# Asking for every second weight unit of an MLP from ScalarE's queue

### Which function is being tuned?

```python
def squared_relu_mlp(h, w_up, w_down):
    return jnp.square(jax.nn.relu(h @ w_up)) @ w_down

def sublayer(x, c_act, w_ada, b_ada, g_pre, g_post, fn):
    shift, scale, gate = jnp.split(c_act @ w_ada + b_ada, 3, axis=-1)
    h = rmsnorm(x, g_pre) * (1 + scale[:, None, :]) + shift[:, None, :]
    return x + gate[:, None, :] * rmsnorm(fn(h), g_post)
...
        x = sublayer(x, c_act, ada_w[i, 0], ada_b[i, 0], norm_pre[i, 0], norm_post[i, 0], mixer)
        mlp = functools.partial(squared_relu_mlp, w_up=mlp_up[i], w_down=mlp_down[i])
        x = sublayer(x, c_act, ada_w[i, 1], ada_b[i, 1], norm_pre[i, 1], norm_post[i, 1], mlp)
```

### Which lines change?

From the unit that takes the slot of unit ("up", 8), units with an odd place in the order are asked for by ScalarE's queue, unless they are `ada` units or among the last four; SP skips them. ScalarE asks for them within its loop over the units of the MLP, ahead of the work on each unit x, for all places below AT[x] - 2 + 14, and waits as SP did until the unit that held the slot has been read.

```diff
+ACT_LAG = 2
+ACT_FROM = AT["up", 8] + RAW
+
+
+def issued_by_act(u):
+
+    return u >= ACT_FROM and u % 2 == 1 and ORDER[u] not in QUARTERED and ORDER[u][0] != "ada"
...
         for u, x in enumerate(ORDER):
+            if issued_by_act(u):
+                continue
             if u >= RAW:
                 read(sp, ORDER[u - RAW])
...
+        asked = [ACT_FROM]
+
+        def ask_up_to(end):
+
+            for u in range(asked[0], min(end, len(ORDER))):
+                if issued_by_act(u):
+                    read(act, ORDER[u - RAW])
+                    act.dma_start(raw[:, u % RAW, :], units[ORDER[u][0]][ORDER[u][1]]).then_inc(raw_full[u % RAW], 16)
+            asked[0] = max(asked[0], end)
+
         hidden_out(0)
         for step in STEPS[1:]:
             kind, c = step
             for i in range(4):
                 x = (kind, 4 * c + i)
+                ask_up_to(AT[x] - ACT_LAG + RAW)
                 if x in QUARTERED:
```

### What did one profiled run look like?

The page is one execution under the profiler, slowest core; times in us unless marked ns, Lnnn a source line. Parts: engine busy times, 40 slices in busy tenths (PEclk is TensorE's granted clock), DMA queues, the critical chain, the costliest instruction groups (busy, mean ns, idle before and its releaser), DMA issues.

```text
span 851.9 us, 6692 instructions; the slowest of 8 cores (846.2 to 852.6 us)
## 1 busy us (share of the span) xinstructions
PE 663.3 (78%) x2448; PEld 401.3 (47%) x2448; DVE 583.7 (69%) x501; ACT 314.5 (37%) x335; POOL 31.3 (4%) x31
## 2 busy tenths in 40 slices
PE   6458699997899999596697758658659887777875
PEld 2123334387666784132364435335436544554453
DVE  5789766766386783227787776676677676767587
ACT  3320120121211220005355344354445556556476
POOL 1092000000000000000000000000000000000001
PEclk9859689998999999898898888889789999999998
DMA  9999999999999999999999999999999999999992
GB/s 279 343 344 340 335 318 335 347 342 340 326 336 346 345 336 336 345 346 340 332 347 343 342 335 340 341 344 333 338 343 343 340 333 341 347 342 332 340 282 79
DMA packets 40757, 281.02 MB, mean 330 GB/s; under 512 B 4563, under 2 KB 4691, under 8 KB 7126
## 3 DMA queue, kind: packets, MB, share of 16 engines
q1 hardware_dynamic: 40640, 280.08, 97.2%
q10 hardware_dynamic: 86, 0.53, 0.2%
HBM read 280.07 MB, written 0.52 MB: 329 GB/s over the span
## 4 chain that ended last, share of the span: by engine, by line
DMA 56%; PE 19%; DVE 15%; SPq 5%; ACT 4%; issue 2%; DVEq 0%; ACTq 0%
DMA raw<-w_dn 31%; DMA raw<-w_ada 10%; DMA raw<-w_up 9%; DVE acc L598 9%; PE ps L887 6%; SPq L299 4%; DMA raw<-w_uk 4%; DVE split L779 3%; ACT split L479 2%; PE ps L946 2%; PE ps L883 2%; DMA raw<-w_uq 2%; PE ps L858 2%; PE ps L892 1%; PE ps L982 1%
## 5 line engine op out<-in xcount | busy, mean ns | idle before, releaser
L779 DVE TENSOR_TENSOR split<-raw,split 128x2048 fp32r<-128x2048 f32 x107 | 244.6, 2291 | 118.7 <-ACT split L479 118.4
L598 DVE SCALAR_TENSOR_TENSOR acc<-raw,csil,acc 128x1024 f32<-128x1024 f32 x180 | 233.6, 1298 | 63.5 <-DMA raw<-w_ada 54.8
L479 ACT ACTIVATE split<-raw 128x2048 fp32r<-128x2048 f32 x107 | 204.2, 1912 | 179.3 <-DMA raw<-w_up 121.6
L1055 PE MATMUL ps<-split,h_parts 128*128 128x512 f32 x192 | 91.3, 475 | 73.3 <-DVE split L779 70.4
L1055 PE MATMUL ps<-split,small 128*128 128x512 f32 x252 | 103.0, 409 | 35.4 <-DVE split L779 35.2
L1056 PE MATMUL ps<-split,small 128*128 128x512 f32 x252 | 98.6, 391 | 0.0
L1055 PEld LDWEIGHTS ps<-split,h_parts 128*128 128x128 f32 x192 | 43.4, 226 | 104.5 <-issue 63.3
L1056 PE MATMUL ps<-split,h_parts 128*128 128x512 f32 x192 | 86.3, 450 | 0.0
L1055 PEld LDWEIGHTS ps<-split,small 128*128 128x128 f32 x252 | 47.2, 187 | 62.2 <-issue 53.7
L887 PE MATMUL ps<-raw,feat 128*128 128x512 f32 x128 | 65.6, 659 | 0.0
L1073 PE MATMUL ps<-raw,feat 128*64 128x512 f32 x128 | 58.4, 598 | 0.0
(11 more groups left out here) (150 smaller groups left out, 620.4 us busy)
## 6 DMA issues: line engine op xcount, KB each, us to landing
raw<-w_ada SPq DMA_DIRECT2D x96, 1024.0 KB, 31.3
raw<-w_up SPq DMA_DIRECT2D x64, 1024.0 KB, 33.7
raw<-w_dn SPq DMA_DIRECT2D x60, 1024.0 KB, 33.6
raw<-w_wo SPq DMA_DIRECT2D x16, 1024.0 KB, 29.1
raw<-w_uq SPq DMA_DIRECT2D x6, 1024.0 KB, 20.8
feat<-xt SPq DMA_DIRECT2D x4, 1024.0 KB, 17.1
raw<-w_cq SPq DMA_DIRECT2D x4, 1024.0 KB, 28.8
raw<-w_ckv SPq DMA_DIRECT2D x4, 1024.0 KB, 30.1
```

The source lines that it names most:

```text
L479: A(parts_of(x)[0], src, ACT.Copy).then_inc(hi_done, 1)
L598: op_ = V.scalar_tensor_tensor(out=to, in0=src[:, k], scalar=csil[:, 0, row:row + 1], in1=to, op0=ALU.mult, op1=ALU.add)
L779: V.tensor_tensor(low, src, high.bitcast(F32), ALU.subtract).then_inc(lo_done, 1)
L1055: M(o, st, low[:, cols], start=first, stop=False)
```

### What were the times without the change?

| what | value |
|---|---|
| time, median of 3 runs (range) | 854.28 us (854.01 to 862.66) |
| the profiled execution's own time | 854.75 us |
| its span on the core shown | 851.9 us on the page; 846.2 to 852.6 us over the cores |
| read from HBM, mean rate | 280.07 MB, 330 GB/s over the span |
| busy: TensorE, VectorE, ScalarE | 78%, 69%, 37% of the span |
| chain that ended last, by engine | DMA 56%, TensorE 19%, VectorE 15% |

### What happened to the run time?

The edit cost 0.87% of the run time.

The changed kernel takes 863.72 us (median of 13 runs, 860.56 to 866.93); the kernel before, run beside it, takes 856.08 us (13 runs, 852.07 to 862.66). The ratio is 1.0087, with a 95% interval of 1.0068 to 1.0106: slower by 7.6 us. (A ratio compares the runs of two kernels taken side by side, and need not be the exact quotient of the two medians.) The profiled execution took 863.79 us, and its cores spanned 853.0 to 862.0 us.

A forecast was written before the change was run, and what follows sets the result against it. The prediction took the stream of weights, about 3.08 us per 1 MB unit, to bound the kernel. It summed 854.3 - 1 (faster stream) + 1 (later or out-of-order units at the end) to about 854 us, range 847 to 865 us.

The forecast's parts named there:

- The kernel is bound by its stream of weights, and a second queue does not speed it up: MLP: weights stream at 338 to 344 GB/s, DMA busy 0.99 to 1.00; two queues gain at best 4 us.
- A request holds ScalarE for about 0.5 us, off the path: MLP: ScalarE's 50 requests cost about 25 us, spread over 340 us in which it has idle time.
- The way to the slower side that was named: MLP: requests hold ScalarE 3 us each, making it the limit, about 878 us; slower by over 1% had chance 0.20.
- A later request for odd units and units that land out of order may cost 1 or 2 us at the end: End of the kernel: late requests and out-of-order landing might add 1 or 2 us; the sum counted 1.
- a queue holds about half of the 14 slots: MLP after the change: each queue holds about half the 14 slots, so one ScalarE request takes about 0.5 us.
- The time, 854 us: Whole kernel: 854.3 - 1 + 1, about 854 us.
- within 1%: Whole kernel: the time stays within 1% of the kernel before, chance 0.66.

### Why was the prediction wrong in its time and right in its bound?

**The main cause.** The kernel became 0.87% slower (interval 0.68% to 1.06%; 863.7 us against 856.1 us) because the weights arrive out of order at the end. All of them have landed about as early as before: the last at 838.3 us instead of 836.8 us, mean of the eight cores. But TensorE ends 9.8 us after that instead of 2.7 us. That difference of 7.1 us and the 1.5 us of the later landing make up the 8.6 us by which TensorE ends later in the two profiled executions. The 1.5 us need not be an effect of the change: with the requests alone on ScalarE, which cost nothing that can be measured, the last landing was at 839.4 us.

**How it comes about.** Two queues that both have work share the DMA engines about evenly, however many units each holds: from 458 to 464 us on the slowest core, ScalarE's queue held one unit and SP's 9 or 10, and they had 49.3% and 47.4% of the engines' time. The Trainium skill, page "DMA: Bandwidth & Descriptors", section "Queues, rings and completion order", says that each engine goes round-robin between the queues that have work, one packet at a time; the trace agrees, with these two shares. An even division takes no notice of which unit was asked for first. Late in the MLP SP's units landed 40.3 us after they were asked for, and ScalarE's 13.2 us after (33.9 us for all in the kernel before). A pair of units takes 2 x 3.08 = 6.2 us, so SP's queue held about 40.3 / 6.2 = 6.5 units and ScalarE's about 13.2 / 6.2 = 2.1. The second queue starts empty while the first is full, and that stays so: on the slowest core, ScalarE's first unit was asked for at 454.5 us and landed at 465.8 us, while the unit just ahead of it in the order was asked for at 452.3 us and landed at 496.5 us. The units are used strictly in order. So those of ScalarE lay in their slots for a median of 15 to 24 us, by core, before they were converted, and 3.25 of them lay there (mean of the cores) when the last unit of `w_up`, one of SP's, was taken up. They took up room in the stream that units needed sooner did not get. As an estimate, 3.25 x 3.08 us is 10.0 us, and with the 1.5 us of the later landings that makes 11.5 of the 12.2 us by which that unit was taken up later (812.5 against 800.3 us). In the middle of the MLP this costs nothing that can be measured, as the stream never stops (ScalarE asking for its first 33 units only: ratio 1.0002); at the end it is a stack that has to be worked off without the cover of a transfer. The engines work it off faster than the stream brought it: from that unit on, the last 13 units took 35.5 us up to TensorE's end (812.5 to 848.1 us) instead of 39.2 us (800.3 to 839.5 us). This gives back 3.6 us of the 12.2.

**What shows that it is the cause.** With ScalarE asking for only its last 17 units, the kernel took 864.3 us (ratio 1.0085, interval 1.0059 to 1.0112): the whole loss. With only its first 33, 855.9 us (1.0002, 0.9974 to 1.0031): none of it. With all 50 but each asked for six places later, so that 1 unit instead of 3.25 had landed ahead at the end, 858.2 us (1.0018, 0.9977 to 1.0059): most of it gone, though every request came later, and a small rest possible. With the 50 requests and their waits on ScalarE but the transfers left with SP, 857.1 us (1.0004, 0.9980 to 1.0028): the requests are not the cost. TensorE's time behind the last landing follows: 11.1 us with the last 17 units, 2.4 with the first 33, 4.4 with the later requests, 3.2 with the requests alone.

**Point by point.**

- *The kernel is bound by its stream of weights, and a second queue does not speed it up*: right. From 740 to 800 us the rate was 341 GB/s after and 344 GB/s before, at a DMA share of 1.00 both times. The same page of the Trainium skill, section "Issuing engines are not separate DMA queues", says that asking from several engines saves only the time of issuing; the trace agrees, as SP's request fell from a median of 2.5 us to 0.33 us and the time did not fall.
- *A request holds ScalarE for about 0.5 us, off the path*: right, and rather less: 0.334 us, 17 us for all 50; with the requests alone on ScalarE the kernel took the same time within the noise (1.0004). The way to the slower side that was named, a ScalarE held for 3 us by each request and 878 us, did not come.
- *A later request for odd units and units that land out of order may cost 1 or 2 us at the end*: this is the term that was mis-sized. It cost 7 to 9 us. The picture behind it was that after the change "a queue holds about half of the 14 slots". That came out for SP's queue, with 6 or 7 units, and not for ScalarE's, which held about 2; the rest of ScalarE's slots lay filled and waiting. Most of this could have been estimated. At the pace of the stream, the 33.6 us to landing in the profile before mean 11 units in one queue, and a queue that starts empty beside it must overtake by several units if the two share the engines evenly. Each one that has overtaken then puts the end back by an estimated 3.08 us at most.
- *The time, 854 us*: 9.7 us too low against the 863.7 us measured; 1.8 us of that is the kernel before, which took 856.1 us beside it and not 854.3 us. The range of 847 to 865 us holds the result, and so does the case "within 1%", the likeliest one given. Both hold narrowly, the range by 1.3 us and the 1% with an interval that reaches 1.06%. No term of the sum leads there, so it is the width of the range that holds the result and not its reasoning. The forecast had no change, and there is one.

### What carries over to other kernels?

Two queues on the same DMA engines do not keep the order of one: each gets its share whatever it holds, so the shorter queue overtakes (here 13.2 us to landing against 40.3 us). Where a ring of slots is used in order, spreading its requests over two queues takes slots and stream from the units that are needed next; it is harmless in mid-stream and costs at the end, by our estimate up to the pace of the stream for each unit that has overtaken. If a second queue is wanted, hand the requests back to one queue before the tail (that alone recovered everything here, ratio 1.0002), or ask on the short queue only about as early as a unit takes to land there (ratio 1.0018, with a small rest of the loss possible).

### What did the runs show of the hardware that was not expected?

- A request is short until its queue has some ten units to land. Over all cores of the six traces, SP's requests in the MLP took a median of 0.33 us and never more than 1.0 us when 8 or fewer units of its queue were still to land; in the kernel before, with 10 or 11, the median was 2.6 us, and with 12 it was 8.3 us.
- Asking later made SP's units land no sooner: 38.9 us after the request with ScalarE's requests six places later, as against 39.7 us. The two queues again had 51.2% and 48.3% of the engines from 740 to 800 us, and SP asks as far ahead as the slots allow.
- The 16 engines' parts of one unit don't land together. On some cores one part came well behind the other 15: a median of 5.6 us behind on core 4 before the change, and 8.0 us on core 5 and 6.6 us on core 6 after it, for SP's units from place 195 on. It is not the cause of the loss: core 7 after the change has 0.6 us there, and its TensorE still ends 8.3 us after its last weight (2.2 us before).
